# Three of the eleven k-tile pairs of every down projection computed by seven block products instead of eight

### Which function is being tuned?

```python
def swiglu_ffn(h, w_in, w_out):
    g, u = jnp.split(h @ w_in, 2, axis=-1)
    return (jax.nn.silu(g) * u) @ w_out          # (256 x 2816) @ (2816 x 1024)
...
    for l in range(L):
        x = x + 0.5 * swiglu_ffn(rmsnorm(x, norm_ffn1[l]), ffn1_w_in[l], ffn1_w_out[l])
        ...   # token mixers, cross attention
        x = x + 0.5 * swiglu_ffn(rmsnorm(x, norm_ffn2[l]), ffn2_w_in[l], ffn2_w_out[l])
    return rmsnorm(x, norm_final)
```

### What does the change do?

For k tiles 0 to 5, taken as three pairs, the 2x2 block product (two token tiles and two k tiles by two k tiles and two column halves) is formed by Strassen's method in Winograd's order: seven block products from sums of the hidden tiles and sums of the weight blocks. A unit "singles" holds the four weight blocks of a pair, of which three are used as they are; VectorE writes the four weight sums into the next slot, and the unit "sums" uses them without a load. VectorE forms the token sums when it splits the hidden tiles of chunks 0 to 2, and splits them into hi and lo (`sum_hi` on ScalarE, `sum_lo` on VectorE) in the last chunk, into the space of `xT`. The products that several output blocks share stand in banks of their own and are added into `xs` by VectorE (`shares`, `last_shares`). The units of the down projection come in the order of `DOWN`.

```diff
+    SEVEN = 3
+    DOWN = [("rows", 0, 6, 4), ("singles", 0), ("sums", 0), ("rows", 0, 10, 4), ("singles", 1), ("sums", 1), ("rows", 0, 14, 4),
+            ("singles", 2), ("sums", 2), ("rows", 0, 18, 4), ("rows", 1, 6, 4), ("rows", 1, 18, 2), ("rows", 1, 20, 2),
+            ("rows", 1, 10, 4), ("rows", 1, 14, 4)]
+    D_SUMS = [i for i, e in enumerate(DOWN) if e[0] == "sums"]
+    D_LAST = [max(i for i, e in enumerate(DOWN) if e[:2] == ("rows", n)) for n in range(2)]
...
+        s_sum = [xg[:, 0, :], xg[:, 1, :]] + [arena[:, S_AT + i * GN:S_AT + (i + 1) * GN] for i in range(SEVEN - 2)]
+        s_parts = [xT[:, 2 * p:2 * p + 2, :, :] for p in range(SEVEN)]
...
+        def product_banks(f):
+
+            return {1: tb[0], 5: tb[1], 7: acc[SEVEN_PAIR[f]][0], 6: acc[SEVEN_PAIR[f]][1]}
...
+                    if e[0] == "rows":
+                        unit(u, at, wide_parts(u, src_out, l, e[2], e[3], e[1] * GN))
+                    elif e[0] == "singles":
+                        unit(u, at, square_parts(u, src_out, l, 2 * e[1]))
+                    else:
+                        sp.wait_ge(w_split, at.at(UNITS, u + 1))
+                        sp.sem_inc(w_landed[u % SLOTS], 32)
...
             def split_hi(u, at):
 
                 n = unit_kt(u) * GN
-                act.wait_ge(w_landed[u % SLOTS], at.at(32 * (UNITS // SLOTS), 32 * (u // SLOTS + 1)))
+                f, e = down(u)
+                if e and e[0] == "sums":
+                    act.wait_ge(t_ready, at.at(2 * SEVEN, SEVEN * f + e[1] + 1))
+                else:
+                    act.wait_ge(w_landed[u % SLOTS], at.at(32 * (UNITS // SLOTS), 32 * (u // SLOTS + 1)))
                 act.wait_ge(unit_done, at.at(2 * UNITS, 2 * u + 2))
-                act.copy(w_hi[:, u % SLOTS, 0:n], w_raw[:, u % SLOTS, 0:n]).then_inc(w_split_hi, 1)
+                if e and e[0] == "singles":
+                    act.copy(w_hi[:, u % SLOTS, 0:GN], w_raw[:, u % SLOTS, 0:GN])
+                    act.copy(w_hi[:, u % SLOTS, 2 * GN:n], w_raw[:, u % SLOTS, 2 * GN:n]).then_inc(w_split_hi, 1)
+                else:
+                    act.copy(w_hi[:, u % SLOTS, 0:n], w_raw[:, u % SLOTS, 0:n]).then_inc(w_split_hi, 1)
...
+                    if c == FC - 1:
+                        sum_hi(0)
                     split_hi(base + 2 * c + 4, at)
                     if (l, f) == (0, 0) and 3 <= c < 5:
                         act.wait_ge(mem_landed, 16)
...
                             square(mem_sb, *part[i], 4 + i)
                     if c:
                         hidden_hi(c - 1)
+                    if c == FC - 1:
+                        for p in range(1, SEVEN):
+                            sum_hi(p)
                     split_hi(base + 2 * c + 5, at)
...
+                def sum_hi(p):
+                    at = Layer(l)
+                    act.wait_ge(s_sum_ready, at.at(2 * SEVEN, SEVEN * f + p + 1))
+                    act.wait_ge(unit_done, at.at(2 * UNITS, 2 * SLOTS + 2 * (base + 2 * FC - 1) + 2))
+                    act.copy(s_parts[p][:, :, 0, :], s_sum[p].rearrange("p (a s) -> p a s", a=2)).then_inc(s_hi_ready, 1)
+
                 for c in range(FC):
                     chunk(c, Layer(l))
                 split_hi(base + 2 * FC + 4, Layer(l))
+                split_hi(base + 2 * FC + 5, Layer(l))
                 hidden_hi(FC - 1)
-                state["next"] = base + 2 * FC + 5
+                state["next"] = base + 2 * FC + 6
...
             def split_lo(u, at):
 
                 n = unit_kt(u) * GN
+                f, e = down(u)
+                if e and e[0] == "singles":
+                    weight_sums(u, at)
                 dve.wait_ge(w_split_hi, at.at(UNITS, u + 1))
-                dve.tensor_tensor(w_lo[:, u % SLOTS, 0:n], w_raw[:, u % SLOTS, 0:n],
-                                  w_hi[:, u % SLOTS, 0:n].bitcast(F32), ALU.subtract).then_inc(w_split, 1)
+                if e and e[0] == "singles":
+                    dve.tensor_tensor(w_lo[:, u % SLOTS, 0:GN], w_raw[:, u % SLOTS, 0:GN],
+                                      w_hi[:, u % SLOTS, 0:GN].bitcast(F32), ALU.subtract)
+                    dve.tensor_tensor(w_lo[:, u % SLOTS, 2 * GN:n], w_raw[:, u % SLOTS, 2 * GN:n],
+                                      w_hi[:, u % SLOTS, 2 * GN:n].bitcast(F32), ALU.subtract).then_inc(w_split, 1)
+                else:
+                    dve.tensor_tensor(w_lo[:, u % SLOTS, 0:n], w_raw[:, u % SLOTS, 0:n],
+                                      w_hi[:, u % SLOTS, 0:n].bitcast(F32), ALU.subtract).then_inc(w_split, 1)
+
+            def weight_sums(u, at):
+
+                w = w_raw[:, u % SLOTS, :].rearrange("p (i j n) -> p i j n", i=2, j=2)
+                s = w_raw[:, (u + 1) % SLOTS, :].rearrange("p (c n) -> p c n", c=4)
+                dve.wait_ge(w_landed[u % SLOTS], at.at(32 * (UNITS // SLOTS), 32 * (u // SLOTS + 1)))
+                dve.wait_ge(w_split, at.at(UNITS, SLOTS + u - 1))
+                steps.link(dve.tensor_tensor(s[:, 0:2, :], w[:, :, 1, :], w[:, 0, :, :], ALU.subtract))
+                steps.link(dve.tensor_tensor(s[:, 2, :], w[:, 1, 1, :], s[:, 0, :], ALU.subtract))
+                dve.tensor_tensor(s[:, 3, :], w[:, 1, 0, :], s[:, 2, :], ALU.subtract).then_inc(t_ready, 1)
...
+                    if c == FC - 1:
+                        sum_lo(0)
                     split_lo(base + 2 * c + 4, at)
...
                     if c:
                         hidden_lo(c - 1)
+                    if c == FC - 1:
+                        for p in range(1, SEVEN):
+                            sum_lo(p)
                     split_lo(base + 2 * c + 5, at)
...
                 def hidden_lo(c):
                     g = chunk_no(l, f, c)
                     dve.wait_ge(hT_hi_ready, g + 1)
+                    if c < SEVEN:
+                        token_sums(c, hfeat[:, g % 2, :].rearrange("p (a k t s) -> p k t a s", a=NBLK, k=2, t=T))
                     rows = slice(2 * c, 2 * c + 2)
                     dve.tensor_tensor(hT_lo[:, rows, :].rearrange("p k (t a s) -> p k t a s", t=T, a=NBLK),
                                       hfeat[:, g % 2, :].rearrange("p (a k t s) -> p k t a s", a=NBLK, k=2, t=T),
                                       hT_hi[:, rows, :].rearrange("p k (t a s) -> p k t a s", t=T, a=NBLK).bitcast(F32),
                                       ALU.subtract).then_inc(hT_ready, 1)
 
+                def token_sums(p, h):
+                    s = s_sum[p].rearrange("p (i a s) -> p i a s", i=4, a=NBLK)
+                    n = steps.mark(dve.tensor_tensor(s[:, 0, :, :], h[:, 0, 1, :, :], h[:, 1, 1, :, :], ALU.add))
+                    dve.tensor_tensor(s[:, 2, :, :], h[:, 0, 0, :, :], h[:, 0, 1, :, :], ALU.subtract)
+                    steps.wait(n)
+                    steps.link(dve.tensor_tensor(s[:, 1, :, :], s[:, 0, :, :], h[:, 0, 0, :, :], ALU.subtract))
+                    dve.tensor_tensor(s[:, 3, :, :], h[:, 1, 0, :, :], s[:, 1, :, :], ALU.subtract).then_inc(s_sum_ready, 1)
+
+                def sum_lo(p):
+                    dve.wait_ge(s_hi_ready, Layer(l).at(2 * SEVEN, SEVEN * f + p + 1))
+                    dve.tensor_tensor(s_parts[p][:, :, 1, :], s_sum[p].rearrange("p (a s) -> p a s", a=2),
+                                      s_parts[p][:, :, 0, :].bitcast(F32), ALU.subtract).then_inc(s_ready, 1)
+
                 for c in range(FC):
                     chunk(c, Layer(l))
                 split_lo(base + 2 * FC + 4, Layer(l))
+                split_lo(base + 2 * FC + 5, Layer(l))
                 hidden_lo(FC - 1)
-                state["next"] = base + 2 * FC + 5
+                state["next"] = base + 2 * FC + 6
+
+            def into_x(n, t, src, scalar):
+
+                o = xs[:, t, n * GN:(n + 1) * GN]
+                if scalar is None:
+                    return steps.mark(dve.tensor_tensor(o, src, o, ALU.add))
+                return steps.mark(dve.scalar_tensor_tensor(out=o, in0=src, scalar=scalar, in1=o, op0=ALU.mult, op1=ALU.add))
+
+            def shares(f, at):
+
+                u = (U_F1O, U_F2O)[f] + D_SUMS[-1]
+                m = product_banks(f)
+                dve.wait_ge(unit_done, at.at(2 * UNITS, 2 * SLOTS + 2 * u + 2))
+                dve.wait_ge(shared_ready, at.at(2, f + 1))
+                into_x(0, 0, shared, None)
+                steps.link(dve.scalar_tensor_tensor(out=shared_6, in0=m[6][:, :], scalar=0.5, in1=shared, op0=ALU.mult, op1=ALU.add))
+                steps.link(dve.scalar_tensor_tensor(out=shared, in0=m[7][:, :], scalar=0.5, in1=shared_6, op0=ALU.mult, op1=ALU.add))
+                steps.wait(into_x(0, 1, shared, None))
+
+            def last_shares(f):
+
+                m5 = product_banks(f)[5]
+                n = [into_x(1, 0, shared_6, None), into_x(1, 1, shared, None)]
+                for t in range(T):
+                    steps.wait(n[t])
+                    n[t] = into_x(1, t, m5[:, :], 0.5)
```

(147 more changed lines are left out.)

1 line of the change is left out of this document (added).

### Where does the old version spend its time?

One profiled execution on the slowest core, in us unless ns is written; L12 is line 12 of the kernel. 1 busy time (PEld: TensorE's weight loads), 2 busy tenths in 40 slices (PEclk: granted clock), 3 DMA queues, 4 the chain that ended last, 5 costly groups with the idle time before them and its releaser, 6 DMA issues.

```text
span 1101.8 us, 14159 instructions
## 1 busy us (share of the span) xinstructions
PE 1088.5 (99%) x5356; PEld 921.0 (84%) x5356; DVE 724.6 (66%) x848; ACT 543.7 (49%) x608; POOL 394.6 (36%) x775
## 2 busy tenths in 40 slices
PE   8999999999999999999999999999999999999996
PEld 7887888889898888888888888888988988888885
DVE  6665556799776755655665665568997766666552
ACT  6453444754556544443454544357455645444431
POOL 0678632000000057673226858210000003686800
PEclk9999999999999999999999999999999999999998
DMA  8977556653653476765667676555455436677651
GB/s 279 283 228 232 179 191 224 204 178 127 218 192 108 144 227 216 217 214 201 212 208 216 206 234 203 199 196 199 146 178 187 171 125 193 211 215 230 201 192 57
DMA packets 183364, 215.92 MB, mean 196 GB/s; under 512 B 18986, under 2 KB 138358, under 8 KB 183296
## 3 DMA queue, kind: packets, MB, share of 16 engines
q1 hardware_dynamic: 158144, 200.82, 55.2%
q0 software_dynamic: 24064, 13.16, 4.4%
q10 hardware_dynamic: 1088, 1.05, 0.3%
HBM read 200.79 MB, written 1.05 MB: 183 GB/s over the span
## 4 chain that ended last, share of the span: by engine, by line
PE 86%; issue 6%; POOL 3%; DVE 2%; DMA 2%; ACT 1%; DVEq 0%; POOLq 0%; SPq 0%; ACTq 0%
PE acc L1391 24%; PE acc L1393 24%; PE acc L1392 24%; PE acc L1407 3%; PE acc L1409 3%; PE acc L1408 3%; POOL kT L423 3%; PE turn L1287 2%; DMA kT<-kT 1%; DVE w_lo L791 1%; ACT w_hi L461 1%; PE acc L1354 1%; PE acc L1371 0%; PE acc L1360 0%; PE acc L1588 0%
## 5 line engine op out<-in xcount | busy, mean ns | idle before, releaser
L791 DVE TENSOR_TENSOR w_lo<-w_raw,w_hi 128x2048 fp32r<-128x2048 f32 (+1 forms) x190 | 426.7, 2250 | 196.7 <-ACT w_hi L461 196.6
L461 ACT CAST w_hi<-w_raw 128x2048 fp32r<-128x2048 f32 (+1 forms) x190 | 355.3, 1871 | 139.2 <-PE acc L1393 127.1
L423 POOL DMA_DIRECT2D kT<-kT x704 | 344.7, 498 | 164.4 <-DVE kT L923 122.4
L1391 PE MATMUL acc<-w_hi,xT 128*128 128x512 f32 x808 | 316.7, 392 | 0.0
L1393 PE MATMUL acc<-w_hi,xT 128*128 128x512 f32 x808 | 314.7, 389 | 0.0
L1392 PE MATMUL acc<-w_lo,xT 128*128 128x512 f32 x808 | 314.4, 389 | 0.0
L1391 PE MATMUL acc<-w_hi,hT 128*128 128x512 f32 x544 | 213.2, 392 | 0.0
L1393 PE MATMUL acc<-w_hi,hT 128*128 128x512 f32 x544 | 211.9, 389 | 0.0
L1392 PE MATMUL acc<-w_lo,hT 128*128 128x512 f32 x544 | 211.8, 389 | 0.0
L412 POOL TENSOR_TENSOR rstd<-var,mhalf 128x2 f32<-128x2 f32 x14 | 22.4, 1597 | 479.1 <-DVE var L847 332.4
L1393 PEld LDWEIGHTS acc<-w_hi,xT 128*128 128x128 f32 x808 | 151.7, 188 | 31.9
(11 more groups left out here) (148 smaller groups left out, 923.7 us busy)
## 6 DMA issues: line engine op xcount, KB each, us to landing
w_raw<-in_ffn_w_in SPq DMA_DIRECT2D x172, 512.0 KB, 4.8
w_raw<-in_ffn_w_out SPq DMA_DIRECT2D x80, 512.0 KB, 4.4
w_raw<-in_mix_w_in SPq DMA_DIRECT2D x32, 512.0 KB, 4.5
w_raw<-in_xattn_wkv SPq DMA_DIRECT2D x32, 512.0 KB, 4.3
kT<-kT POOLq DMA_DIRECT2D x704, 16.0 KB, 3.3
w_raw<-in_mix_w_out SPq DMA_DIRECT2D x16, 512.0 KB, 4.1
w_raw<-in_xattn_wq SPq DMA_DIRECT2D x16, 512.0 KB, 4.5
w_raw<-in_xattn_wo SPq DMA_DIRECT2D x16, 512.0 KB, 4.2
```

The lines of the kernel that those rows point to most:

```text
L423: pool.dma_start(hfeat[B * q:B * q + B, g % 2, a * RUN:(a + 1) * RUN], hblk[B * a:B * a + B, g % 2, q * RUN:(q + 1) * RUN]).then_inc(hfeat ...
L461: act.copy(w_hi[:, u % SLOTS, 0:n], w_raw[:, u % SLOTS, 0:n]).then_inc(w_split_hi, 1)
L791: dve.tensor_tensor(w_lo[:, u % SLOTS, 0:n], w_raw[:, u % SLOTS, 0:n], w_hi[:, u % SLOTS, 0:n].bitcast(F32), ALU.subtract).then_inc(w_spli ...
L1391: pe.matmul(o, hi, wh, start=(first and i == 0), stop=False)
```

### How fast was the old version?

| | before |
|---|---|
| median of 3 runs | 1103.48 us (1102.86 to 1103.87) |
| the profiled execution: its time, its span | 1103.8 us, 1101.8 us |
| PE (TensorE matmul) busy | 1088.5 us, 99% |
| DVE (VectorE) busy | 724.6 us, 66% |
| ACT (ScalarE) busy | 543.7 us, 49% |
| POOL (GpSimd) busy | 394.6 us, 36% |
| mean DMA rate | 196 GB/s |
| granted TensorE clock, share of full | 0.997 |

### What happened to the run time?

Change in run time: +0.63%.

The kernel after takes 1110.10 us (median of 5 runs, 1108.42 to 1112.26) against 1103.64 us before: ratio 1.0063, 95% interval 1.0051 to 1.0075. It is 6.5 us slower, though it has 36 matmuls fewer. The profiled execution took 1112.26 us.

What follows compares the result with a forecast made beforehand. TensorE was taken to bound the kernel, gapless in the down projections. About 18 us of new waits against 8.2 us saved gave some 10 us more; predicted 1112 us, range 1097 to 1121, slower at 0.75.

Steps and rivals of the forecast that it cites:

- The saving of 8.2 us: TensorE in the down projections of four FFNs: 36 matmuls fewer at 0.227 us each, 8.2 us saved.
- The wait for the third four-tile unit: Following rows unit, first FFN: its cast and split stand behind the last hidden split, losing another 2 to 3 us.
- The wait for the second four-tile unit: Next rows unit, first FFN: split needed by 146.4, done at about 151.7, some 5 us late.
- a list of VectorE's operations: VectorE ahead of that rows split, first FFN: weight sums 2.5, singles' split 1.8 and others, ending about 151.7.
- the old trace's 137.3 us: VectorE, first FFN: frees itself from the hidden split at 137.3, where the listed operations start.
- about 18 us of waits: TensorE, all four FFNs: about 18 us of new waits against 8.2 us saved, some 10 us more.
- 7 to 8 us in the first FFN: First FFN's down projection: some 5 us at one rows unit plus 2 to 3 us at the following one.
- 3 to 7 in each of the three others: Other FFNs: estimated 3 to 7 us lost; copy and some clears missing, hidden tiles may land earlier.

### Why the time rose, point by point

**Main cause.** The saved product is real, but TensorE waits longer for weight splits (10.1 us in the profiled execution) than the 8.2 us it saves, because VectorE and ScalarE work in a fixed order and that order puts other work ahead of a split that TensorE needs next. The change makes two stretches of TensorE's work behind each of the first three four-tile units short (2.0 and 2.7 us instead of 5.4 and 5.4), so the next four-tile unit needs its split 27 matmuls, 6.1 us, sooner. In the profiled execution the four down projections took 247.7 us instead of 239.5 before, where 255 matmuls each without a gap would have taken 231.2. Moving splits ahead of work that the next unit does not use, at the same arithmetic, brought the time from 1110.1 to 1102.7 us, level with before (ratio 0.9997 [0.9985, 1.0009]). Leaving out the weight sums as well, with the hidden tiles of the last two chunks moved behind the splits, brought 1096.39 us. So of the 13.7 us between the two ends, 7.4 came with the order alone and 6.3 with leaving out the weight sums once the order was right.

**The saving of 8.2 us** (36 matmuls at a pitch of 0.227 us) was right. In that last kernel TensorE is almost without gaps and the time is 1103.26 - 1096.39 = 6.9 us below before; the down projections sum to 232.7 us against 239.5. So the token sums, the shared products and the shorter blocks cost about 1.3 us together; the interval of the ratio (0.9920 to 0.9954) puts the gain at 5.1 to 8.8 us. In its profiled execution the down projections are 1.5 us above the gapless 231.2, of which 0.8 us lie in the first FFN, with its copy of `memT`.

**The wait for the third four-tile unit.** The prediction said that its split stands behind the hidden tiles of the last chunk, which come back from the shuffle some 12 us after the transpose, and that 2 to 3 us are lost. It happened in all four FFNs, at 0.8 us in the first and 0.9 to 2.2 in the others. Splitting that unit first, and nothing else, took the waits away but for 0.2 us and brought 1105.1 us. The mechanism is shown; the size was too large.

**The wait for the second four-tile unit.** The prediction said about 5 us in the first FFN, from a list of VectorE's operations with the weight sums the largest. It was none in the first FFN and 1.5 to 1.7 us in the others. The list was about right in length (14.4 us, 13.7 measured), but it was started from the old trace's 137.3 us, when the hidden tiles came late; in the new trace they were there 3.6 us earlier. A start that was itself set by a DMA landing was taken as fixed. In its place the first FFN lost 1.8 us one unit earlier, at a copy of `memT` that stands behind a split: a wait that the prediction did not list. That wait hid the other: without it TensorE would have come to the second four-tile unit about 1.7 us before its split was done (an estimate from the pitch).

**The weight sums as the cause of that wait** were only half of it. Without them alone the kernel took 1110.75 us, no less than with them, since the shuffled tiles of chunk 9, the last but one, stand ahead of the same split and are then what ends last. With the splits ahead of these tiles too, the sums are worth 1102.63 - 1096.39 = 6.2 us. Two waits lay side by side at one place, and taking either away alone was worth nothing there: leaving out the sums alone moved the time from 1110.1 to 1110.75 us, and moving the split ahead of chunk 9 with the sums kept, the other splits being moved already, from 1102.73 to 1102.63.

**The sum.** Predicted were about 18 us of waits against 8.2 saved. At the median the loss is 1110.1 - (1103.6 - 8.2) = 14.7 us, so the outcome of +6.5 us, against +8.5 forecast, came from the same balance, with the waits some 3 us too large. That the total came so near is in part luck. The prediction's own terms, 7 to 8 us in the first FFN and 3 to 7 in each of the three others, add up to 16 to 29 us, and its 18 was taken near the low end; 18 less 8.2 gives some 10 us more, and the forecast was put at 8.5. The first FFN, the only one worked out term by term, lost 3.3 us beyond its gapless time in the profiled execution, less than half of what was predicted; the others, which were plain estimates, lost 5.9, 3.8 and 3.5. One part was not in the forecast at all: after a wait of 2.2 us TensorE's granted clock fell to 0.51 for 3.4 us, and eight matmuls at 0.43 us cost 1.6 us more in the profiled execution.

**On engines in program order.** In the second FFN TensorE was done with the third four-tile unit's slot at about 513 us, but ScalarE rounded the unit only at 515.57, directly behind the hidden tiles (515.05), which it does not use. Moving this split ahead of the tiles was worth 5.0 us (1110.1 to 1105.1). The Trainium skill ("TensorE: Matmul & The Clock Gate", section "Architectural detail: the array is 16× 32×32, not 1× 128×128") says that ScalarE and VectorE take their queues strictly in order. The traces agree.

**What stays open.** With the right order and the sums kept, the kernel is still 6.2 to 6.3 us slower than without them, in gaps of at most 0.6 us (and 2.1 to 2.4 us at the copy of `memT` in the first FFN, with slow clock behind it). In the profiled executions the first FFN holds 3.5 of the 7.3 us by which their down projections differ. By the code the copy empties the second `turn` bank, into which the sums unit writes, nine matmuls (2.0 us) behind the place where TensorE waits for it; neither a later wait nor another place for the copy was tried, nor were the weight sums on another engine. Leaving out the sums also frees the weight slots earlier, so some of the 6.2 us may be due to earlier weight loads; no run separates the two.

### What carries over to other kernels?

When a change makes TensorE's work shorter, count per unit, not per kernel, how long the engines that feed it have: here VectorE was busy 66% before and 73% after, yet had no gap ahead of the second four-tile unit's split, and stood idle for tiles ahead of the third's. Read the feeding engine's program order and ask of each operation ahead of the needed one whether the next unit uses it; reordering alone was worth 7.4 us, as much as the whole slowdown of 6.5. Before calling one operation the cause of a wait, ask what would end last without it, and take both away in one run.

### What did the runs show of the hardware?

**Slow clock behind short waits.** In the kernel after a wait of 2.17 us was followed by 3.4 us at a granted clock of 0.51, the lower level (1.2 GHz). In the kernel without weight sums a wait of 2.43 us in the same FFN was followed by matmuls 0.23 to 0.30 us apart, at full clock:

```profile
504.39 0.39 PE L1590 MATMUL acc<-w_hi,hT 128*128 128x512 f32 x1
507.21 0.47 PE L1523 MATMUL acc<-w_hi,hT 128*128 128x512 f32 x1 [2.43 <-DVE w_lo L863]
507.51 0.40 PE L1524 MATMUL acc<-w_lo,hT 128*128 128x512 f32 x1
507.75 0.39 PE L1525 MATMUL acc<-w_hi,hT 128*128 128x512 f32 x1
```

So the length of the wait alone did not decide it. Behind the 2.32 us wait in the next FFN of that same kernel the clock did fall (length in us, busy us of PE, PEld, DVE, ACT, POOL with counts, granted clock, DMA share, GB/s):

```profile
701.10:704.40 3.30, 3.21 (x8) 2.60 (x9) 3.30 (x3) 0.87 (x1) 0.00 (x0) 0.53 0.62 206
```

Over the traces of all eight kernels, the down projections have ten waits of 1.8 us or more. Matmuls at the lower clock followed those of 1.94, 2.17, 2.25, 2.32 and 2.33 us, and none followed those of 1.80, 1.84, 1.99, 2.38 and 2.43 us. Kernels with such waits also spread more from run to run (1099.8 to 1107.4 us with the third split first and the token splits later, 1102.1 to 1104.0 before), which fits a clock that falls in some runs and not in others. The mean granted clock of each run, in the kernel of the wide spread, goes roughly the same way: 0.994 in the longest run, 0.998 in the two shortest. Only one execution of each kernel has a trace, so where the clock fell in the other runs is not shown.

**A faster engine moved a transfer beside another, which then landed later.** With weight sums, the shuffled tiles of chunk 9 were there at most 1.2 us after GpSimd's last issue (498.05 to 499.22); without them, 4.2 us after (497.07 to 501.26). Without the sums VectorE finished the singles' split 2.9 us earlier (496.07 against 498.95, where the FFN itself began 1.0 us earlier), and the next weight load ran while the last tiles were in flight. The same window in the kernel after and in the kernel without sums (the last two columns are DMA share and GB/s):

```profile
497.00:499.20 2.20, 2.20 (x11) 1.85 (x10) 2.20 (x4) 1.92 (x1) 1.06 (x3) 1.00 0.12 30
```

```profile
497.00:499.20 2.20, 2.20 (x12) 1.81 (x11) 2.20 (x2) 0.41 (x1) 0.07 (x1) 1.00 0.91 263
```

The Trainium skill ("DMA: Bandwidth & Descriptors", section "Issuing engines are not separate DMA queues") says that transfers started by ScalarE, SyncE or GpSimd run on the same 16 DMA engines and interleave. This pair of windows fits it, 30 against 263 GB/s with the late landing on the side of the second; but no run moved the load alone, so that the load held up the tiles is not shown.
